# Routing handover of an encoder layer with experts: running sums, a direct first gather, an earlier gate store and a later first down load

### What does this kernel compute?

```python
def moe_ffn(h, w_router, b_router, w1, b1, w2, b2):
    N, D = h.shape                                   # 1024, 1024
    logits = (h @ w_router) + b_router
    top_v, top_i = lax.top_k(logits, TOP_K)          # 4 of 32
    gates = jax.nn.softmax(top_v, axis=-1)
    ...
    def expert_block(args):
        xb, e = args
        gu = xb @ w1[e] + b1[e]
        gate = jnp.minimum(gu[:, :D_FF], SWIGLU_LIMIT)
        lin = jnp.clip(gu[:, D_FF:], -SWIGLU_LIMIT, SWIGLU_LIMIT)
        act = gate * jax.nn.sigmoid(SWIGLU_ALPHA * gate) * (lin + 1.0)
        return act @ w2[e] + b2[e]
    ...
    y = y_pad[dest] * sg[:, None]
    return jax.ops.segment_sum(y, st, num_segments=N)
```

### What does the change do?

It has five edits. `places` adds a running sum `so_far` of the masks of the earlier tiles, kept by VectorE, in one product with the matrix of ones, in place of one product per earlier tile; the final count is one product as well. The gates are stored ahead of SyncE's wait for the scatters. The first gather takes its row numbers directly from the token table's columns, and GpSimd's wait for the stored gates comes behind it. The first down weights wait for the first up step, not for the first gather. The unused transposes are 24 in place of 70.

```diff
--- before.py
+++ after.py
@@ -67,7 +67,7 @@
 PART = D // PARTS
 MOVES = 2 + 2 * PARTS
 
-WARM = 70
+WARM = 24
 
 
 COPIES, SPLITS = 14, 12
@@ -245,6 +245,7 @@
         prod = c(TOPK * E, "p (k e) -> p k e", k=TOPK)
         msum = c(NT * E)
         slotm = c(E)
+        so_far = c(2 * E, "p (a e) -> p a e", a=2)
         ones = c(P)
         before = c(P)
         iota_e = c(E)
@@ -426,13 +427,13 @@
             sp_.wait_ge(cross["made"], NT)
             load_up(wB, HALF, 0, moe["wB_in"])
 
+            sp_.wait_ge(route["gates_made"], 1)
+            sp_.dma_start(gate_rows.rearrange("(t p k) o -> p t (k o)", p=P, k=TOPK), gates[:, :, :]).then_inc(route["saved"], 16)
             sp_.wait_ge(route["scattered"], 16 * TOPK * NT)
             sp_.dma_start(choice_a[:, :], slot_choice[0:P * EC, :].rearrange("(p c) o -> p (c o)", c=EC)).then_inc(route["idx_in"], 16)
             sp_.dma_start(choice_b[:, :], slot_choice[P * EC:CAP * EC, :].rearrange("(p c) o -> p (c o)", c=EC)).then_inc(route["idx_in"], 16)
             sp_.dma_start(choice_o[:, :, :], slot_choice[CAP * EC:POSN * EC, :].rearrange("(j p c) o -> p j (c o)", c=EC, p=OVER)).then_inc(route["idx_in"], 16)
-            sp_.wait_ge(route["gates_made"], 1)
-            sp_.dma_start(gate_rows.rearrange("(t p k) o -> p t (k o)", p=P, k=TOPK), gates[:, :, :]).then_inc(route["saved"], 16)
-            sp_.wait_ge(moe["gathered"], 32)
+            sp_.wait_ge(moe["up"], 1)
             load_down(0, moe["wD_in"])
             load_b2(0, moe["b2_in"])
             with sp_.Fori(0, E - 1) as e:
@@ -614,10 +615,14 @@
                                             oob_is_err=False).then_inc(ns["gathered"], 16)
 
             pool.sem_inc(moe["rows_free"], PRIMED)
+            pool.sem_inc(over["idle"], PRIMED)
+            pool.sem_inc(moe["picked"], 2)
+            pool.wait_ge(route["tokens_made"], 1)
+            for a, (rows, column) in enumerate(((P, token_a[:, 1:2]), (CAP2, token_b[:, 1:2]))):
+                pool.indirect_dma_start(out=xg[0:rows, a, :], out_offset=None, in_=h_rows,
+                                        in_offset=bass.IndirectOffsetOnAxis(column, 0), bounds_check=S - 1,
+                                        oob_is_err=False).then_inc(moe["gathered"], 16)
             pool.wait_ge(route["saved"], 16 * (NT + 3))
-            pool.sem_inc(over["idle"], PRIMED)
-            pool.wait_ge(route["tokens_made"], 1)
-            gather(token_a[:, 1:2], token_b[:, 1:2], moe, 0)
             with pool.Fori(0, E) as e:
                 pool.wait_ge(moe["x_turned"], e * 4 + 4)
                 gather(token_a[:, bass.ds(e + 2, 1)], token_b[:, bass.ds(e + 2, 1)], moe, e + 1)
@@ -914,10 +919,9 @@
                     pe.wait_ge(route["consts"], 2)
                 if t >= 1:
                     pe.wait_ge(route["slots"], t)
-                for t2 in range(t + 1):
-                    last = pe.matmul(bank(7)[:, MEM:MEM + E], ones if t2 < t else before, msum[:, t2 * E:(t2 + 1) * E],
-                                     start=(t2 == 0), stop=(t2 == t))
-                last.then_inc(route["placed"], 1)
+                    pe.matmul(bank(7)[:, MEM:MEM + E], ones, so_far[:, (t - 1) % 2, :], start=True, stop=False)
+                pe.matmul(bank(7)[:, MEM:MEM + E], before, msum[:, t * E:(t + 1) * E], start=(t == 0), stop=True).then_inc(
+                    route["placed"], 1)
 
             def logits(t):
                 pe.wait_ge(norms[2]["copied"], t + 1)
@@ -952,9 +956,7 @@
             routed(NT - 1)
             places(NT - 1)
             pe.wait_ge(route["slots"], NT)
-            for t in range(NT):
-                last = pe.matmul(bank(7)[:, 0:E], ones, msum[:, t * E:(t + 1) * E], start=(t == 0), stop=(t == NT - 1))
-            last.then_inc(route["counted"], 1)
+            pe.matmul(bank(7)[:, 0:E], ones, so_far[:, (NT - 1) % 2, :], start=True, stop=True).then_inc(route["counted"], 1)
 
             for a in range(WARM):
                 pe.transpose(bank(a % 4)[:, 0:P], ident[:, :], ident[:, :])
@@ -1519,6 +1521,11 @@
                                        chosen[:, t, :].rearrange("p (k o) -> p k o", o=1).to_broadcast([P, TOPK, E]), ALU.is_equal))
                 dve.tensor_reduce(msum[:, t * E:(t + 1) * E], oneh[:, a, :, :].rearrange("p k e -> p e k"),
                                   AX.X, ALU.add).then_inc(route["masked"], 1)
+                dve.wait_ge(route["masked"], t + 1)
+                if t == 0:
+                    dve.tensor_copy(so_far[:, 0, :], msum[:, 0:E])
+                else:
+                    dve.tensor_tensor(so_far[:, t % 2, :], so_far[:, (t - 1) % 2, :], msum[:, t * E:(t + 1) * E], ALU.add)
 
             def place(t):
```

### Where does the old version spend its time?

The page is one execution under the profiler, slowest core; times in us unless marked ns, Lnnn a source line. Parts: engine busy times, 40 slices in busy tenths (PEclk is TensorE's granted clock), DMA queues, the critical chain, the costliest instruction groups (busy, mean ns, idle before and its releaser), DMA issues.

```text
span 2667.7 us, 44323 instructions
## 1 busy us (share of the span) xinstructions
PE 2537.2 (95%) x15923; PEld 1999.8 (75%) x15924; DVE 983.4 (37%) x2415; ACT 587.0 (22%) x1099; POOL 357.9 (13%) x526
## 2 busy tenths in 40 slices
PE   7999999999998969999999999999999999999994
PEld 4766677777644767878878787887888788788782
DVE  3553564443321522342322334333233432333433
ACT  4543554433211500110111111111111111111111
POOL 3000000000000140111211111211121121112122
PEclk9999999999999969999999999999999999999997
DMA  5101121010101254896967799989677996888984
GB/s 189 43 18 41 41 59 47 24 46 23 57 0 64 95 178 146 296 341 225 309 230 267 263 314 340 311 283 317 230 268 255 317 327 235 280 265 290 316 290 147
DMA packets 254534, 519.49 MB, mean 195 GB/s; under 512 B 40864, under 2 KB 67200, under 8 KB 254480
## 3 DMA queue, kind: packets, MB, share of 16 engines
q1 hardware_dynamic: 236336, 476.41, 50.3%
q0 software_dynamic: 18144, 42.35, 6.9%
HBM read 489.15 MB, written 44.78 MB: 200 GB/s over the span
## 4 chain that ended last, share of the span: by engine, by line
PE 81%; SPq 10%; issue 5%; DMA 2%; ACT 1%; DVE 1%; POOL 0%; DVEq 0%; POOLq 0%; ACTq 0%
PE PS L991 39%; PE PS L1001 17%; SPq L363 9%; PE PS L840 4%; PE PS L699 4%; PE PS L1012 3%; PE PS L975 2%; PE PS L707 2%; PE PS L800 2%; PE PS L790 1%; PE PS L855 1%; PE PS L900 1%; PE PS L658 1%; PE PS L925 1%; PE PS L866 1%
## 5 line engine op out<-in xcount | busy, mean ns | idle before, releaser
L991 PE MATMUL PS<-hT,arena 128*128 128x128 f32 (+2 forms) x8192 | 1049.2, 291 | 14.0 <-issue 13.9
L991 PEld LDWEIGHTS PS<-hT,arena 128*128 128x128 f32 x8192 | 1045.3, 191 | 14.5 <-issue 14.5
L1001 PE MATMUL PS<-arena,work 128*128 128x512 f32 x1024 | 451.5, 594 | 0.0
L1601 DVE TENSOR_SCALAR hT<-PS,b1T 128x192 f32<-128x192 f32 x256 | 107.0, 418 | 743.7 <-PE PS L991 743.7
L1243 ACT ACTIVATE hT<-hT 128x192 f32<-128x192 f32 x256 | 92.9, 363 | 1279.3 <-DVE hT L1603 1279.3
L1001 PEld LDWEIGHTS PS<-arena,work 128*128 128x128 f32 x1024 | 189.5, 190 | 220.4 <-issue 220.4
L699 PE MATMUL PS<-hT,arena 128*128 128x512 f32 x512 | 221.6, 593 | 6.0 <-DMA arena<-in_w_in 4.2
L699 PEld LDWEIGHTS PS<-hT,arena 128*128 128x128 f32 x512 | 96.6, 190 | 125.4 <-issue 120.6
L584 POOL DMA_INDIRECT total<-hT x32 | 52.1, 1627 | 949.2 <-DVE hT L1615 893.6
L1615 DVE SCALAR_TENSOR_TENSOR hT<-PS,hT 128x512 f32<-128x512 f32 x64 | 48.0, 751 | 254.3 <-PE PS L1001 254.3
L1625 DVE TENSOR_TENSOR hT<-PS,work 32x256 f32<-32x256 f32 x256 | 107.2, 419 | 65.6 <-PE PS L1012 51.3
(11 more groups left out here) (185 smaller groups left out, 2376.1 us busy)
## 6 DMA issues: line engine op xcount, KB each, us to landing
arena<-in_w SPq DMA_DIRECT2D x128, 2048.0 KB, 12.6
arena<-in_w SPq DMA_DIRECT2D x32, 4096.0 KB, 17.6
work<-in_b SPq DMA_DIRECT2D x32, 512.0 KB, 18.3
arena<-in_w_in SPq DMA_DIRECT2D x24, 512.0 KB, 5.3
work<-na_bias SPq DMA_DIRECT2D x4, 1472.0 KB, 6.1
total<-xres SPq DMA_DIRECT2D x9, 512.0 KB, 3.6
xres<-in_x SPq DMA_DIRECT2D x8, 512.0 KB, 12.0
h_rows<-work SPq DMA_DIRECT2D x8, 512.0 KB, 2.7
```

The costliest lines, as they stand in the source:

```text
L991: last = pe.matmul(bank(m % 2)[:, g * CAP:g * CAP + cols], buf[:, k, g, (m % 4) * P:(m % 4 + 1) * P], xT[:, k, 0:cols], start=(k == 0), st ...
L1001: last = pe.matmul(bank(2 + h), actT[:, k, 0:P], wD[:, k, h * HALF:(h + 1) * HALF], start=(k == 0), stop=(k == KF - 1))
L1601: dve.tensor_scalar(ep[:, m % 2, 1, :], bank(m % 2)[:, CAP:2 * CAP], b1T[:, bass.ds(e * 16 + 8 + m, 1)], 1.0 + LIMIT, ALU.add, ALU.min)
```

### What were the times without the change?

| what | value |
|---|---|
| median of 3 runs | 2660.53 us (2660.21 to 2660.56) |
| the profiled execution's own time | 2669.43 us |
| its span | 2667.7 us |
| TensorE matmul busy | 2537.2 us, 95% of the span |
| VectorE, ScalarE, GpSimd busy | 37%, 22%, 13% |
| mean granted TensorE clock | 0.98 |
| DMA, mean | 195 GB/s |
| up products (L991) busy | 1049.2 us, x8192 |

### What was expected?

TensorE was taken to set the pace, except idle in the handover from routing to the first expert. Savings of 4.0 + 3.9 + 9.3 = 17.2 us took 2660.5 to 2643 us; predicted 2643.5, range 2637 to 2652.

### Faster or slower?

Change in run time: -0.28%.

The changed kernel takes 2654.73 us (median of 13 runs, 2649.91 to 2656.32) against 2660.53 us (13 runs, 2658.76 to 2667.82); the ratio is 0.9972, with a 95% interval of 0.9963 to 0.9980. It is 5.8 us faster, a third of the 17.2 us that were summed.

The account below looks back on a forecast made before the run.

Parts of the forecast that it names:

- the scatters gain 4.0 us: Routing's token placement: with the running sum, scatters lose their waits for slots, 2.41 us before tile 6 and 1.57 before tile 7.
- the first gather gains 3.9 us: Handover to the first expert: tokens ready at 979.24, gather issued at 983.15 behind gates landing and two copies; 3.9 us saved.
- the wait of 13.33 us before the first up products: Expert loop entry: TensorE's code comes in behind 4 MB of down weights; moving that load leaves 4 us, saving 9.3 us.
- The prediction's own alternative: Wait before the first up products: if only branch and count loading, about 8 us would remain, giving 2652.6 us.
- the shortening reaches the end, as the loop runs on TensorE almost without gaps: From handover through expert loop: time saved before the loop reaches the kernel's end, since TensorE runs there almost without gaps.
- fewer warming transposes cost little: Before the first expert: fewer transposes cost little, as the clock had fallen to 0.59 before the first up step anyway.
- The way to a slower kernel: First up phase: half clock throughout (about 12 us more) and code fetch meeting the moved load: 2665 us; slower chance 0.02.

### Why was the prediction wrong?

The direction was right, and 2654.73 us lies above the range of 2637 to 2652. Of the forecast gain of 17.2 us 11.4 are missing: 1.6 at the scatters and the first gather, 4.5 at the wait before the first up products, and 5.3 in the expert loop. Either of the last two alone would have left the time within the range. The main cause is that the change shifted the code of TensorE's expert loop. The shorter program ahead of it puts the loop's instructions, some 2000, where TensorE fetches some of them again all through the loop: 71 packets of code instead of 35, 36 of them between 1400 and 2550 us where the kernel before has none. They cost 5.3 us at two experts of the profiled execution. Adding 204 instructions back ahead of the loop, with the rest of the change as it is, brought the packets to 26, took every wait of TensorE out of the loop and shortened it from 1657.6 to 1652.0 us. Done with 102 transposes that end before the first rows arrive, it took the kernel from 2654.07 to 2647.03 us on the same chip, though part of these 7.0 us may lie in stages that were not edited, as it did in the traces. And 52 instructions added to the kernel before, which put the loop where the change puts it, brought the packets from 35 to 72 and a loss of 6.4 us at the same two experts.

- **Step: the scatters gain 4.0 us**, as they only waited 2.41 and 1.57 us for slots. The tokens came 3.3 us earlier. Right in mechanism and 0.7 us too much; the last scatter is issued at 969.77 us where it was at 973.22, with no wait for slots left. Both waits had been counted whole, but 0.3 us of issue stands between any two scatters and stays. (What the prediction calls 14 and 4 products are matmul instructions, of seven and two products.)
- **Step: the first gather gains 3.9 us**, by not waiting for the stored gates and two copies. It gained 3.0 us. The forecast had the gather start at once when the tokens are ready, but 0.88 us of handover and issue are left.
- **Step: the wait of 13.33 us before the first up products is code held up by the down load; 4 us would be left, so 9.3 us are saved.** This step failed in its size, and was right that the load lengthens the wait: 8.52 us are left and 4.8 are saved. Putting the load back alone, with the loop's place kept, took that wait from 9.57 to 13.63 us. The 4 us left were an estimate that no row bore: the busy DMA engines and the end of the wait fell together in the trace, and that was read as if nearly the whole wait were contention. The prediction's own alternative, that about 8 us of branch and code loading would remain, is what came; its price of 2652.6 us does not follow from it, as 4.0 + 3.9 + 5.3 us off 2660.5 give 2647.3, and 2652.6 leaves the wait whole. Without the load under way, TensorE stood idle for 8.7 to 10.2 us ahead of the loop in six traces, with the DMA engines 0.2 busy in the four where that was read. The Trainium skill, "Runtime: NRT & Kernel Launch", section "Instruction fetch mechanics", says that a taken branch whose target lies outside the two pages at hand has to wait until a DMA has fetched the target page. The trace agrees, with three packets of code on record in the 8.52 us at the loop's entry.
- **Step: the shortening reaches the end, as the loop runs on TensorE almost without gaps.** This step failed. The head start at the first up products was 11.54 us and 5.8 us arrived. The loop was taken for a stage that the change does not touch, since none of its instructions changed; their addresses did.
- **Step: fewer warming transposes cost little.** Right, for the clock. With 24, 70 and 126 of them the granted clock in the first 10 us of up products was 0.83, 0.82 and 0.82, and the first expert took 66.10, 66.18 and 66.23 us. Between the transposes and these products lie 9.1 us or more in which TensorE stood idle. But they were 92 of the 204 instructions that held the loop in its place.
- **The way to a slower kernel**, as the prediction named it, was a clock that stays at half through the first up phase, priced at 12 us by no row, and a code fetch that meets the moved load. Neither happened: the clock is 0.83 in the first 10 us, TensorE starts the up products at 995.24 us, the load is issued at 1002.41 us, and the up phase of that expert has no gap.

The numbers add up, taken from single profiled executions: 3.3 + 3.0 + 4.8 and 0.4 us of small terms give the 11.5 us of head start; less 5.3 us in the loop are 6.2, against 5.8 in the medians.

What stays open is why the place matters. The Trainium skill, "Runtime: NRT & Kernel Launch", section "Instruction fetch mechanics", gives TensorE 128 KiB for code, refilled in 16 KiB blocks of 256 instructions. As an estimate from these figures, a loop counted as 2010 instructions in the compiled program fits the eight blocks from few places and else lies across nine. That agrees with the three places tried (the place of before, and 52 and 144 instructions further on, modulo 256), but neither the count nor the place of the first instruction in its block is shown by a trace. With an early down load and the loop in its old place two traces have 34 and 35 packets, against 26 without, and a gap at expert 6. Both are of executions well above the kernel's usual time, so whether the packets also come without the gap is not shown, nor why the gap comes only in part of the executions.

### What carries over to other kernels?

The time of a long loop on TensorE can depend on how many instructions stand ahead of it, as that of this loop of some 2000 did: compare the counts of instruction packets, in total and within the loop, before and after any edit, even one that touches nothing in the loop. Transposes in idle time can serve as padding; semaphore increments cost 0.13 us each. And a wait that ends together with a transfer is not all caused by it: price what remains from another place in the trace, or let the range hold it. A single profiled execution can hold a stall that the median lacks, so compare its own time with the median before taking a difference of spans.

### What did the runs show that was not expected?

- TensorE can run a loop of some 2000 instructions (1888 matmuls and weight loads by the kernel's lines) without fetching it again. With the loop in its old place, the DMA view from 1400 to 2550 us has no packet of code while some 23 experts run, of all three sizes. The Trainium skill, "Runtime: NRT & Kernel Launch", section "Instruction fetch mechanics", says that "Prefetch is purely sequential — there's no instruction cache that benefits from spatial locality." Here the measurement decides: code held from an earlier pass is used again.
- A code fetch in the loop costs more than its wait. Behind the 3.40 us gap ahead of expert 18 the granted clock was 0.74 for 6.5 us, and the expert itself then took 1.8 us more than others of its size.
- A load of 4 MB at the loop's entry cost 4.1 us there, and in the profiled execution 7.8 us at expert 6, 350 us later. Once the load had landed before TensorE entered the loop, neither cost was there.
